# One gate-bias tile for two stages, a third split put behind the fourth normalisation, and a gate unit at the head of the attention stage

## The chip, the cores and the metric

The kernel runs on one core of one Trainium2 chip. The metric is the device time of one execution in microseconds (us), taken as the median of several runs. Engines are named as in the profile: PE is TensorE (PEld its weight loads, PEq its sequencer), DVE is VectorE, ACT is ScalarE, POOL is GpSimd, SP is SyncE, which here only issues DMAs and waits.

## What is computed

One layer of a hybrid decoder over 2048 tokens of width 1024. A normalised input is multiplied by one matrix of 40 column tiles of 128 (w_in). Tiles 0 to 15 feed three token mixers, tiles 16 to 39 are gate logits. Cut to what the change touches:

```python
h = layer_norm(x, ln_in_g, ln_in_b)
proj = h @ w_in
y_a = bg_a * conv3(cg_a * h_a)                                # short gated convolution
y_b = stick_breaking_attention(q, k, v)                       # 4 heads of 64
y_c = gelu(u_c) * (tril(w_s) @ layer_norm(gelu(v_c)) + b_s)   # chunks of 128 tokens
gates = sigmoid(gate_logits + b_gate)
merged = sum(gates[i] * (y[i] @ w_br[i]) for i in range(3))
h = layer_norm(alpha * h + merged @ w_o)
h = layer_norm(alpha * h + moe(h))                            # 16 experts, top 2 inside one group
```

## The kernel before

The work is a row of stages, each a block in which every engine has its own program; a stage begins when all engines have left the one ahead. Four stages matter here.

`norm_and_project` normalises the input, keeps its transpose in SBUF as a high and a low part (hT_hi, hT_lo) and makes column tiles 0 to 15. `gates_and_local_mixers` (names with gm_) makes the gate tiles 16 to 27 and beside them the convolution and the spatial gating. `attention_and_gates` (names with at_) makes the gate tiles 28 to 39 and beside them the attention. Merge, output projection and experts follow and are not touched.

**A gate unit** is one column tile of 128 by 512 tokens: 24 matmuls (`product_unit`, lines 68 to 70: 8 slices of the depth, each as high by high, high by low, low by high), then one sigmoid on ACT with the bias of that tile, then a store by SP. SP loads the weights of each tile, ACT makes the high part (line 54) and DVE the low part (line 60), one tile ahead.

**The gate stage** walks four blocks q of 512 tokens for the mixers; each block has 12 gate units, numbered v = 0 to 11, and the mixers' steps are hung on them by number. In PE's program the two kinds of steps are:

- the turn of a chunk (lines 663 and 664, four transposes) at v = 2, 4, 6, 8. It waits for the gelu of gm_vcT on ACT (line 626, ACT's work at v = 0) and for the difference gm_vT on POOL (line 568);
- the mix of a chunk (line 650, eight recorded matmuls) at v = 5, 7, 9, 11. It waits for the normalised chunk gm_vn, whose last step is on POOL (line 577).

A chunk's normalisation goes DVE (statistics, lines 714 to 719), POOL (power, line 573), DVE (line 726), POOL (lines 575 and 577). DVE does it behind its other work of the same v; at v = 0 that is the convolution (lines 686 to 697), nine steps that wait for three loads (line 505).

POOL has a second job in this stage. It splits chunks of other weights, and of the attention's q and k, into a high and a low part in DRAM (ps_raw, ps_pair): ACT makes the high part (`high_chunk`, line 129, at v = 1, 5 and 9), POOL the low part (line 583), and POOL then issues the store (line 586) and the next load (line 588). There are three such splits in a block, and POOL's order is written out by hand:

```python
for q in range(TT):
    difference(q)
    for k in range(CH):
        normalise(CH * q + k)
        if k < PER:
            split(PER * q + k)
```

TT is 4, CH is 4 and PER is 3, so split k follows normalisation k, and the fourth normalisation follows the third split.

At the stage's start SP issues the loads in a fixed order (lines 496 to 521): two for the v part, three for the convolution, then nine small ones, that of the gate biases (gm_b_gate, line 514) first among them. The nine small ones count on one semaphore, small_loaded, for which ACT, DVE and POOL all wait before they do anything with data.

**The attention stage** has its own tile of gate biases (at_b_gate, loaded at line 868) behind the first loads of q, k and dv. ACT waits for it before all else. PE begins with two scores (lines 1013 and 1014), which need q and k from DRAM, then makes gate units 0 and 1, then walks 42 steps of scores, transposes, gate quarters and values. ACT turns each score into a survival value (line 934), POOL masks it, DVE scans it (line 1087).

Of the kernel before, what the change touches and what calls it, by code (L numbers as in the profile page):

```python
# [10 lines left out]
F32 = mybir.dt.float32  # L11
# [3 lines left out]
P = 128  # L15
# [13 lines left out]
HA, BG, CG, Q, K, V, U_C, V_C, GATES = 0, 2, 4, 6, 8, 10, 12, 14, 16  # L29
COLS = 40  # L30
# [371 lines left out]
def gates_and_local_mixers(nc, sem, w_tiles, w_raw, w_hi, w_lo, w_loaded, w_high, w_split, b_gate, projT,  # L402
                           hT_hi, hT_lo, conv_w, sg_w, sg_b, sg_g, sg_bb,
                           dv_nat, v_last, yT, ident, ps, qk_split):

# [5 lines left out]
    PER = LOCAL_GATES // TT  # L411
# [6 lines left out]
    with ExitStack() as ctx:  # L418
        sb = lambda n, s, dt=F32: ctx.enter_context(nc.sbuf_tensor(n, s, dt))
        psum = lambda n, s, dt=F32: ctx.enter_context(nc.psum_tensor(n, s, dt))  # L420
        ot = sb("gm_out", [P, TT, NT])
        bg = sb("gm_b_gate", [P, COLS - GATES])
        conv_u = sb("gm_conv_u", [P, 2, HALO + NT])
# [19 lines left out]
        fT = psum("gm_fT", [P, 4, P])  # L443
        small_loaded = sem("gm_small_loaded")
        passed = sem.keep("passed")
        product_done = sem("gm_product_done")
# [41 lines left out]
        with nc.Block() as block:  # L488

            @block.sync  # L490
            def _(sp):
                def load_v(q):
                    cols = slice(q * NT, (q + 1) * NT)
                    if q > 0:
                        sp.wait_ge(turned, CH * q)
                    sp.dma_start(vcT[:], rows[:, V_C:V_C + 2, cols]).then_inc(v_loaded, 16)
                    sp.dma_start(vT[:, :, 1:], rows[:, V:V + 2, cols]).then_inc(v_loaded, 16)
# [9 lines left out]
                def load_u(q):  # L507
                    if q > 0:
                        sp.wait_ge(yc_stored, 16 * q)
                    sp.dma_start(uT[:], rows[:, U_C:U_C + 2, q * NT:(q + 1) * NT]).then_inc(u_loaded, 16)  # L510

                load_v(0)
                load_conv(0)
                sp.dma_start(bg[:], b_gate).then_inc(small_loaded, 16)
                sp.dma_start(wsT[:], sg_w).then_inc(small_loaded, 16)
# [4 lines left out]
                sp.dma_start(b_row[:], sg_bb.partition_broadcast(P)).then_inc(small_loaded, 16)  # L520
                sp.dma_start(cw[:], conv_w).then_inc(small_loaded, 16)
                for t in range(TT):
                    sp.sem_inc(stored[t], 16)
# [32 lines left out]
            def _(pool):  # L556
# [35 lines left out]
                nc.gpsimd.memset(vT[:, :, 0:1], 0.0).then_inc(halo_done, 1)  # L592
                pool.wait_ge(small_loaded, 9 * 16)

# [4 lines left out]
                for q in range(TT):  # L599
                    difference(q)  # L600
                    for k in range(CH):
                        normalise(CH * q + k)
                        if k < PER:
                            split(PER * q + k)
                pool.wait_ge(ps.stored, 16 * (N_CHUNKS + QK_CHUNKS + 1))

            @block.scalar
            def _(act):
                act.sem_inc(evacuated, TT)  # L609
                act.wait_ge(small_loaded, 9 * 16)  # L610
                for q in range(TT):
                    for v in range(UNITS):
                        g, t = PER * q + v // TT, v % TT
                        if t == 0:
                            high_weights(nc, act, w_raw, w_hi, w_loaded, w_high, (g + 1) % 2,
                                         (GATES + g + 1) // 2 + 1)
                        act.wait_ge(stored[t], 16 * g + 16)
                        act.wait_ge(product_done, TT * g + t + 1)
                        act.sem_inc(passed, 1)
                        nc.scalar.activation(ot[:, t], acc[:, t], ACT.Sigmoid, bias=bg[:, g:g + 1]  # L620
                                             ).then_inc(evacuated, 1)
                        if t == 1:
                            high_chunk(act, ps, FIRST_QK - 1 + g)
                        if v == 0:
                            act.wait_ge(v_loaded, 32 * q + 32)
                            nc.scalar.activation(vcT[:], vcT[:], ACT.Gelu_apprx_tanh).then_inc(gelu_v, 1)
                        if v == 2:
                            act.wait_ge(u_loaded, 16 * q + 16)
                            nc.scalar.activation(uT[:], uT[:], ACT.Gelu_apprx_tanh).then_inc(gelu_u, 1)
                        if v + 1 in turn_at:  # L630
                            chunk = CH * q + turn_at[v + 1]
                            if chunk > 0:
                                act.wait_ge(dv_stored, 16 * chunk)
                            act.wait_ge(turned, chunk + 1)
                            nc.scalar.copy(dv[:, :, 0], dv_ps[:, 0:H]).then_inc(dv_high, 1)
# [38 lines left out]
            def _(dve):  # L674
# [53 lines left out]

                dve.wait_ge(small_loaded, 9 * 16)
                dve.wait_ge(consts, 2)  # L730
# [13 lines left out]
def attention_and_gates(nc, sem, w_tiles, w_raw, w_hi, w_lo, w_loaded, w_high, w_split, b_gate, projT,  # L744
                        hT_hi, hT_lo, dv_nat, v_last, qk_split, yT, ident):

# [15 lines left out]
    QUARTERS = 4  # L762
# [22 lines left out]
    with ExitStack() as ctx:  # L785
        sb = lambda n, s, dt=F32: ctx.enter_context(nc.sbuf_tensor(n, s, dt))
        ps = lambda n, s, dt=F32: ctx.enter_context(nc.psum_tensor(n, s, dt))
        bg = sb("at_b_gate", [P, COLS - GATES])
        ot = sb("at_out", [P, GB, NT])
# [12 lines left out]
        consts = sem("at_consts")  # L802
        bg_loaded = sem("at_bg_loaded")
        q_loaded = [sem(f"at_q_loaded{i}") for i in range(QS)]
# [25 lines left out]
        with nc.Block() as block:  # L830

            @block.sync
            def _(sp):
# [33 lines left out]
                load_dv(0)  # L867
                sp.dma_start(bg[:], b_gate).then_inc(bg_loaded, 16)
                load_q(1)
# [57 lines left out]
            def _(act):  # L927
# [33 lines left out]

                act.wait_ge(bg_loaded, 16)
                survive(0)
                survive(1)
                for u in range(due(0) // QUARTERS):
                    gate_unit(u)
# [19 lines left out]
            def _(pe):  # L986
# [40 lines left out]
                def values(u):  # L1027
# [12 lines left out]
                    op.then_inc(av_done, 1)  # L1040

                scores(0)
                scores(1)
# [983 lines left out]
def hybrid_decoder_layer(nc, x, ln_in_g, ln_in_b, w_in, b_gate, conv_w, sg_w, sg_b, sg_ln_g, sg_ln_b,  # L2027
# [7 lines left out]
    dv_nat = scratch("dv_scratch", [S, 2 * W])  # L2035
# [6 lines left out]
    with ExitStack() as ctx:  # L2042
# [3 lines left out]
        with ExitStack() as phase:  # L2046
# [7 lines left out]
            weights = (w_raw, w_hi, w_lo, w_loaded, w_high, w_split)  # L2054
            v_last = phase.enter_context(nc.sbuf_tensor("v_last", [P, 2, TILES], F32))
            presplit = phase.enter_context(ExitStack())
            ps_raw = presplit.enter_context(nc.sbuf_tensor("ps_raw", [P, D], F32))
# [3 lines left out]
            gates_and_local_mixers(nc, sem, w_in, *weights, b_gate, projT, hT_hi, hT_lo, conv_w,  # L2061
                                   sg_w, sg_b, sg_ln_g, sg_ln_b, dv_nat, v_last, yT, ident, ps, qk_split)
            presplit.close()
            attention_and_gates(nc, sem, w_in, *weights, b_gate, projT, hT_hi, hT_lo, dv_nat, v_last, qk_split, yT,
                                ident)
        with nc.sbuf_tensor("w_br_raw", [P, 3 * W // P, D], F32) as w_br_raw:
# [58 lines left out]
```

## Time and profile before

| what | value |
|---|---|
| median of 3 runs | 2118.54 us (2117.54 to 2118.67) |
| the profiled execution, its own time | 2119.38 us |
| its span in the trace | 2117.9 us |
| mean granted clock of TensorE in it | 0.947 of 2.4 GHz |
| PE busy | 1868.4 us (88%) |
| DVE busy | 825.2 us (39%) |
| POOL busy | 569.9 us (27%) |
| ACT busy | 502.5 us (24%) |

In the trace the gate stage lasts from 438.4 to about 755 us and the attention stage from there to about 1234 us. Of the gate stage's 312 us PE is busy for 294.0 us, of the attention stage's 479 us for 459.9 us. A busy share is an average; what a stage's time depends on is read from the waits of the engine that is busy nearly all the time, here PE.

How to read the rows of a timeline further down: start in us, length in us, engine, line, operation, what it writes and what it reads, sizes, the count, and in brackets how long the engine stood idle before it and what ended that. One row can stand for several merged instructions. Matmuls are pipelined: the pitch from one start to the next is what a matmul takes, the length shown is longer.

### The profile page before, as it was taken

What the parts mean: (1) busy time and instruction counts of PE and PEld (TensorE: products, weight loads), DVE (VectorE), ACT (ScalarE), POOL (GpSimd) and SP (SyncE); (2) the same over time, 40 slices, a digit from 0 to 9 for tenths busy, and PEclk for the clock granted to TensorE, in tenths of its full rate; (3) what the DMA queues carried; (4) which work ended last, traced back from release to release, by engine and by line L of the source; (5) the groups of instructions that cost most, each with busy time, mean ns of one, the idle gap of its engine ahead of it and who ended that gap; (6) DMA issues with size and microseconds to landing.
All of it is one profiled execution on the core that took longest, in us unless ns stands there. A gap on an engine that the chain in (4) does not pass through costs nothing. (4 is left out here: it accounts for less than half of the span.)

```text
span 2117.9 us, 25191 instructions
## 1 busy us (share of the span) xinstructions
PE 1868.4 (88%) x8520; PEld 1490.7 (70%) x8521; DVE 825.2 (39%) x1230; ACT 502.5 (24%) x754; POOL 569.9 (27%) x529
## 2 busy tenths in 40 slices
PE   3799999969999979999999958877999539999996
PEld 3588888857877768877787846655888527666773
DVE  7701101022232226666566646764333302232322
ACT  2222222222332224444444421002111001011100
POOL 5613333322222301111102000002444332434443
PEclk9999999979999989999999979988999669999998
DMA  6646666656465441323222058894334371524410
GB/s 228 204 141 222 218 220 223 208 182 204 165 209 203 172 139 62 101 60 93 73 72 78 28 192 262 252 261 147 114 119 129 149 268 64 209 72 188 168 47 30
DMA packets 137517, 327.09 MB, mean 154 GB/s; under 512 B 17889, under 2 KB 43105, under 8 KB 127585
## 3 DMA queue, kind: packets, MB, share of 16 engines
q1 hardware_dynamic: 119024, 242.12, 34.2%
q0 software_dynamic: 18416, 83.96, 11.8%
q8 instruction: 46, 0.75, 0.2%
q14 instruction: 31, 0.25, 0.0%
HBM read 196.92 MB, written 130.69 MB: 155 GB/s over the span
## 5 line engine op out<-in xcount | busy, mean ns | idle before, releaser
L60 DVE TENSOR_TENSOR w_lo<-w_raw,w_hi 128x1024 fp32r<-128x1024 f32 x40 | 68.0, 1699 | 454.3 <-ACT w_hi L54 454.3
L68 PE MATMUL np_acc<-hT_hi,w_hi 128*128 128x512 f32 (+1 forms) x512 | 203.3, 397 | 4.4 <-DVE hT_lo L327 3.4
L69 PE MATMUL np_acc<-hT_lo,w_hi 128*128 128x512 f32 (+1 forms) x512 | 201.6, 394 | 0.0
L70 PE MATMUL np_acc<-hT_hi,w_lo 128*128 128x512 f32 (+1 forms) x512 | 201.4, 393 | 0.0
L1087 DVE TENSOR_TENSOR_SCAN at_s<-at_s 128x512 f32<-128x512 f32 (+3 forms) x160 | 175.1, 1095 | 66.5 <-POOL at_s L899 36.6
L68 PE MATMUL gm_acc<-hT_hi,w_hi 128*128 128x512 f32 x384 | 157.5, 410 | 15.7 <-ACTq L609 15.7
L69 PE MATMUL gm_acc<-hT_lo,w_hi 128*128 128x512 f32 x384 | 153.5, 400 | 0.0
L70 PE MATMUL gm_acc<-hT_hi,w_lo 128*128 128x512 f32 x384 | 152.6, 397 | 0.0
L68 PE MATMUL at_acc<-hT_hi,w_hi 128*128 128x512 f32 x384 | 152.0, 396 | 0.0
L70 PE MATMUL at_acc<-hT_hi,w_lo 128*128 128x512 f32 x384 | 151.5, 394 | 0.0
L69 PE MATMUL at_acc<-hT_lo,w_hi 128*128 128x512 f32 x384 | 151.4, 394 | 0.0
L1970 PE MATMUL ex_y<-dn_raw,ex_hT_sb 128*128 x304 | 133.7, 593 | 1.2 <-DVE ex_o L1993 1.2
L1935 PE MATMUL ex_gu<-gu_w,ex_xT_hi 128*128 x304 | 128.1, 421 | 5.1 <-DVE ex_xT_lo L1983 5.1
L1503 PE MATMUL mo_out<-mo_w_hi,mo_m_hi 128*128 128x512 f32 x256 | 103.4, 404 | 22.7 <-DVE mo_m_lo L1463 22.7
L135 POOL TENSOR_TENSOR ps_pair<-ps_raw,ps_pair 128x1024 fp32r<-128x1024 f32 x28 | 66.9, 2388 | 210.0 <-ACT ps_pair L129 210.0
L1091 DVE TENSOR_TENSOR at_b_lo<-at_t_ps,at_b_hi 128x512 fp32r<-128x512 f32 (+3 forms) x160 | 93.3, 603 | 72.7 <-ACT at_b_hi L941 72.5
L1283 PE MATMUL mb_acc<-mb_y_hi,mb_w_hi 128*128 128x512 f32 x192 | 80.2, 418 | 45.1 <-DVE mb_y_lo L1235 22.9
L1937 PE MATMUL ex_gu<-gu_w,ex_xT_hi 128*128 x304 | 120.1, 395 | 0.0
L1936 PE MATMUL ex_gu<-gu_w,ex_xT_lo 128*128 x304 | 120.0, 395 | 0.0
L68 PEld LDWEIGHTS np_acc<-hT_hi,w_hi 128*128 128x128 f32 x512 | 97.5, 190 | 25.9 <-issue 4.3
L941 ACT CAST at_b_hi<-at_t_ps 128x512 fp32r<-128x512 f32 (+3 forms) x160 | 79.7, 526 | 148.2 <-PE at_y_ps L1036 128.9
L70 PEld LDWEIGHTS np_acc<-hT_hi,w_lo 128*128 128x128 f32 x512 | 97.4, 190 | 20.4
(205 smaller groups left out, 3595.4 us busy)
## 6 DMA issues: line engine op xcount, KB each, us to landing
ex_split_scratch<-ps_pair POOLq DMA_DIRECT2D x32, 1024.0 KB, 5.4
gu_w<-ex_split_scratch SPq DMA_DIRECT2D x32, 1024.0 KB, 9.0
mb_gate<-projT_scratch SPq DMA_DIRECT2D x36, 768.0 KB, 8.3
w_raw<-w_in_in SPq DMA_DIRECT2D x40, 512.0 KB, 4.4
ps_raw<-gu_w_in POOLq DMA_DIRECT2D x32, 512.0 KB, 6.0
projT_scratch<-np_out SPq DMA_DIRECT2D x64, 256.0 KB, 2.4
projT_scratch<-gm_out SPq DMA_DIRECT2D x48, 256.0 KB, 2.5
projT_scratch<-at_out SPq DMA_DIRECT2D x48, 256.0 KB, 2.4
```

The source lines that it names most:

```text
L68: nc.tensor.matmul(out, w_hi[:, b, w], hT_hi[:, k, x], start=k == 0, stop=False)
L69: nc.tensor.matmul(out, w_hi[:, b, w], hT_lo[:, k, x], start=False, stop=False)
L70: last = nc.tensor.matmul(out, w_lo[:, b, w], hT_hi[:, k, x], start=False, stop=k == KT - 1)
L941: nc.scalar.copy(b_hi[:, u % RB, left(u):NT], t_ps[:, u % TB, left(u):NT]).then_inc(high_done, 1)
L1087: nc.vector.tensor_tensor_scan(x, x, x, start, ALU.mult, ALU.min).then_inc(scanned, 1)
L1091: nc.vector.tensor_tensor(b_lo[:, u % RB, left(u):NT], t_ps[:, u % TB, left(u):NT], f32(b_hi[:, u % RB, left(u):NT]), ALU.subtract).then_i ...
L1283: nc.tensor.matmul(out, w_hi[:, ik, c], y_hi[:, b, ik], start=k == 0, stop=False)
L1503: nc.tensor.matmul(o, m_hi[:, b, k], w_hi[:, k, x], start=k == 0, stop=False)
L1935: nc.tensor.matmul(gu_ps[:, c], xT_hi[:, i], w(0, cols), start=i == 0, stop=False)
L1936: nc.tensor.matmul(gu_ps[:, c], xT_lo[:, i], w(0, cols), start=False, stop=False)
L1937: last = nc.tensor.matmul(gu_ps[:, c], xT_hi[:, i], w(1, cols), start=False, stop=i == GUC - 1)
L1970: last = nc.tensor.matmul(y[:, c], hT_sb[:, e], w.rearrange("p o n -> p (o n)"), start=e == 0, stop=e == EG - 1)
```

## The change

Three edits.

1. The gate biases get one tile, bg, that lives through both stages. SP loads it as the first transfer of the gate stage, on a semaphore of its own, and ACT waits for that one alone; POOL and DVE wait for the eight small loads that are left. The three loads for the convolution go behind the small ones. The attention stage loads no biases and ACT waits for none there.
2. In POOL's program of the gate stage the third split of each block goes behind the fourth normalisation.
3. The attention stage begins with gate unit 0 on PE and on ACT, ahead of the first two scores; gate unit 1 stays behind them.

```diff
@@ gates_and_local_mixers @@
-        bg = sb("gm_b_gate", [P, COLS - GATES])
...
+        bg_loaded = sem("gm_bg_loaded")
...
+                sp.dma_start(bg[:], b_gate).then_inc(bg_loaded, 16)
                 load_v(0)
-                load_conv(0)
-                sp.dma_start(bg[:], b_gate).then_inc(small_loaded, 16)
                 sp.dma_start(wsT[:], sg_w).then_inc(small_loaded, 16)
...
                 sp.dma_start(cw[:], conv_w).then_inc(small_loaded, 16)
+                load_conv(0)
...
@@ POOL @@
-                pool.wait_ge(small_loaded, 9 * 16)
+                pool.wait_ge(small_loaded, 8 * 16)
...
                     for k in range(CH):
                         normalise(CH * q + k)
-                        if k < PER:
+                        if k < PER - 1:
                             split(PER * q + k)
+                    split(PER * q + PER - 1)
...
@@ ACT @@
                 act.sem_inc(evacuated, TT)
-                act.wait_ge(small_loaded, 9 * 16)
+                act.wait_ge(bg_loaded, 16)
...
@@ DVE @@
-                dve.wait_ge(small_loaded, 9 * 16)
+                dve.wait_ge(small_loaded, 8 * 16)
...
@@ attention_and_gates @@
-        bg = sb("at_b_gate", [P, COLS - GATES])
...
                 load_dv(0)
-                sp.dma_start(bg[:], b_gate).then_inc(bg_loaded, 16)
                 load_q(1)
...
@@ ACT @@
-                act.wait_ge(bg_loaded, 16)
+                gate_unit(0)
                 survive(0)
                 survive(1)
-                for u in range(due(0) // QUARTERS):
+                for u in range(1, due(0) // QUARTERS):
                     gate_unit(u)
...
@@ PE @@
+                gates(QUARTERS)
                 scores(0)
                 scores(1)
                 gates(due(0))
...
@@ hybrid_decoder_layer @@
+            bg = phase.enter_context(nc.sbuf_tensor("bg", [P, COLS - GATES], F32))
```

SP's program at the head of the gate stage. Names: gm_vcT and gm_vT are the v part, gm_conv_* the convolution's, w_raw the weights of the next tile. Before:

```order
L496 DMA gm_vcT<-projT_scratch 128x2x512
L497 DMA gm_vT<-projT_scratch 128x2x512
L505 DMA gm_conv_u<-projT_scratch 128x2x512
L505 DMA gm_conv_c<-projT_scratch 128x2x512
L505 DMA gm_conv_b<-projT_scratch 128x2x512
L514 DMA gm_b_gate<-b_gate_in 128x24
L515 DMA gm_wsT<-sg_w_in 128x512
L517 DMA gm_bias<-sg_b_in 64x128 x4
L519 DMA gm_g<-sg_ln_g_in 128x256
L520 DMA gm_b<-sg_ln_b_in 128x256
L521 DMA gm_cw<-conv_w_in 128x6
L47 DMA w_raw<-w_in_in 128x1024
```

And with the change:

```order
L512 DMA bg<-b_gate_in 128x24
L496 DMA gm_vcT<-projT_scratch 128x2x512
L497 DMA gm_vT<-projT_scratch 128x2x512
L514 DMA gm_wsT<-sg_w_in 128x512
L516 DMA gm_bias<-sg_b_in 64x128 x4
L518 DMA gm_g<-sg_ln_g_in 128x256
L519 DMA gm_b<-sg_ln_b_in 128x256
L520 DMA gm_cw<-conv_w_in 128x6
L505 DMA gm_conv_u<-projT_scratch 128x2x512
L505 DMA gm_conv_c<-projT_scratch 128x2x512
L505 DMA gm_conv_b<-projT_scratch 128x2x512
L47 DMA w_raw<-w_in_in 128x1024
```

The bias load went from sixth place to first, and the eight small loads from behind the convolution's three to ahead of them; the number of transfers is the same.

POOL's program at the end of the first full block (third and fourth chunk, then the next block's difference). Before:

```order
L573 TENSOR_TENSOR gm_mv<-gm_mv,gm_half 128x1
L575 TENSOR_TENSOR gm_vn<-gm_vn,gm_g 128x256
L577 TENSOR_TENSOR gm_vn<-gm_vn,gm_b 128x256
L583 TENSOR_TENSOR ps_pair<-ps_raw,ps_pair 128x1024
L586 DMA qk_split_scratch<-ps_pair 128x2048
L588 DMA ps_raw<-projT_scratch 128x1024
L573 TENSOR_TENSOR gm_mv<-gm_mv,gm_half 128x1
L575 TENSOR_TENSOR gm_vn<-gm_vn,gm_g 128x256
L577 TENSOR_TENSOR gm_vn<-gm_vn,gm_b 128x256
L561 COPY gm_vT<-v_last 128x2
L563 COPY v_last<-gm_vT 128x2x4
L568 TENSOR_TENSOR gm_vT<-gm_vT 128x2x512
```

And with the change:

```order
L573 TENSOR_TENSOR gm_mv<-gm_mv,gm_half 128x1
L575 TENSOR_TENSOR gm_vn<-gm_vn,gm_g 128x256
L577 TENSOR_TENSOR gm_vn<-gm_vn,gm_b 128x256
L573 TENSOR_TENSOR gm_mv<-gm_mv,gm_half 128x1
L575 TENSOR_TENSOR gm_vn<-gm_vn,gm_g 128x256
L577 TENSOR_TENSOR gm_vn<-gm_vn,gm_b 128x256
L583 TENSOR_TENSOR ps_pair<-ps_raw,ps_pair 128x1024
L586 DMA qk_split_scratch<-ps_pair 128x2048
L588 DMA ps_raw<-projT_scratch 128x1024
L561 COPY gm_vT<-v_last 128x2
L563 COPY v_last<-gm_vT 128x2x4
L568 TENSOR_TENSOR gm_vT<-gm_vT 128x2x512
```

The low part, its store and the next load went from ahead of the fourth normalisation to between it and the next block's difference. The same holds in all four blocks.

ACT's program at the head of the attention stage (line 54 is the high part of the next tile's weights, L934 or L932 a score's survival). Before:

```order
L926 UNCONDITIONAL_BRANCH
L934 ACTIVATE at_s<-at_z_ps 128x128
L934 ACTIVATE at_s<-at_z_ps 128x256
L54 CAST w_hi<-w_raw 128x1024
L959 ACTIVATE at_out<-at_acc,at_b_gate 128x512 x2
L934 ACTIVATE at_s<-at_z_ps 128x384
L934 ACTIVATE at_s<-at_z_ps 128x512
```

And with the change:

```order
L924 UNCONDITIONAL_BRANCH
L54 CAST w_hi<-w_raw 128x1024
L957 ACTIVATE at_out<-at_acc,bg 128x512
L932 ACTIVATE at_s<-at_z_ps 128x128
L932 ACTIVATE at_s<-at_z_ps 128x256
L957 ACTIVATE at_out<-at_acc,bg 128x512
L932 ACTIVATE at_s<-at_z_ps 128x384
L932 ACTIVATE at_s<-at_z_ps 128x512
```

One of the two gate sigmoids, with the cast, went ahead of the first two survivals. On PE the four matmuls of the first two scores went behind the first 24 gate matmuls in the same way.

## Rows read from the trace of the kernel before

**Rows 1.** Waits of PE from 425 to 1240 us: total us, times, longest
```profile
PE gm_fT L650 <- POOL gm_vn L577: 12.2, 4, 3.2
PE at_y_ps L1036 <- DVE at_b_lo L1091: 11.3, 9, 1.8
```

**Rows 2.** Timeline of SP, ACT, POOL and DVE, head of the gate stage
```profile
438.42 0.41 SPq L496 DMA_DIRECT2D gm_vcT<-projT_scratch  x1
...
446.21 0.43 SPq L521 DMA_DIRECT2D gm_cw<-conv_w_in  x1
...
451.67 1.05 ACT L54 CAST w_hi<-w_raw 128x1024 fp32r<-128x1024 f32 x1 [25.24 <-DMA gm_cw<-conv_w_in]
...
456.03 1.06 ACT L626 ACTIVATE gm_vcT<-gm_vcT 128x1024 f32<-128x1024 f32 x1
...
452.64 1.89 POOL L568 TENSOR_TENSOR gm_vT<-gm_vT 128x1024 f32<-128x1024 f32 x1 [0.15 <-POOL v_last L563]
...
452.85 2.77 DVE L60 TENSOR_TENSOR w_lo<-w_raw,w_hi 128x1024 fp32r<-128x1024 f32 x1 [44.64 <-ACT w_hi L54]
...
464.07 0.54 DVE L726 TENSOR_SCALAR gm_vn<-gm_vc_ps,gm_mv 128x256 f32<-128x256 f32 x1 [0.34 <-POOL gm_mv L573]
```

**Rows 3.** DMA issues from 425 to 480 us: count, KB each, us to landing
```profile
gm_conv_b<-projT_scratch SPq DMA_DIRECT2D x1, 512.0 KB, 8.5
...
gm_b_gate<-b_gate_in SPq DMA_DIRECT2D x1, 12.0 KB, 7.9
gm_cw<-conv_w_in SPq DMA_DIRECT2D x1, 3.0 KB, 5.4
```

**Rows 4.** Timeline of PE, head of the gate stage
```profile
438.60 0.77 PE L68 MATMUL gm_acc<-hT_hi,w_hi 128*128 128x512 f32 x1 [15.68 <-ACTq L609]
...
446.70 0.39 PE L70 MATMUL gm_acc<-hT_hi,w_lo 128*128 128x512 f32 x1
...
452.14 0.39 PE L70 MATMUL gm_acc<-hT_hi,w_lo 128*128 128x512 f32 x1
457.14 0.48 PE L663 MATMUL gm_vc_ps<-ident,gm_vcT 128*128 128x128 f32 x1 [4.61 <-ACT gm_vcT L626]
...
464.97 0.39 PE L70 MATMUL gm_acc<-hT_hi,w_lo 128*128 128x512 f32 x1
...
470.41 0.39 PE L70 MATMUL gm_acc<-hT_hi,w_lo 128*128 128x512 f32 x1
...
476.34 0.39 PE L70 MATMUL gm_acc<-hT_hi,w_lo 128*128 128x512 f32 x1
...
482.63 0.39 PE L70 MATMUL gm_acc<-hT_hi,w_lo 128*128 128x512 f32 x1
```

**Rows 5.** Timeline of DVE, POOL and PE, end of the first block
```profile
502.81 0.15 DVE L719 TENSOR_SCALAR gm_mv<-gm_mv 128x1 f32<-128x1 f32 x1
...
509.28 2.40 POOL L583 TENSOR_TENSOR ps_pair<-ps_raw,ps_pair 128x1024 fp32r<-128x1024 f32 x1 [17.38 <-ACT ps_pair L129]
...
512.51 0.39 PE L70 MATMUL gm_acc<-hT_hi,w_lo 128*128 128x512 f32 x1
...
516.08 1.02 PE L650 MATMUL gm_fT<-gm_wsT,gm_vn 128*64 128x128 f32 x8 [3.18 <-POOL gm_vn L577]
...
523.57 0.39 PE L70 MATMUL gm_acc<-hT_hi,w_lo 128*128 128x512 f32 x1
```

**Rows 6.** Timeline of POOL and PE, head of the second block
```profile
523.29 1.90 POOL L568 TENSOR_TENSOR gm_vT<-gm_vT 128x1024 f32<-128x1024 f32 x1
...
534.68 0.27 PE L663 MATMUL gm_vc_ps<-ident,gm_vcT 128*128 128x128 f32 x1
```

**Rows 7.** Timeline of SP and PE, head of the attention stage
```profile
755.17 2.37 SPq L840 DMA_DIRECT2D at_q<-qk_split_scratch  x4
...
761.66 0.45 PE L1013 MATMUL at_z_ps<-at_k,at_q 128*128 128x128 f32 x1 [12.27 <-DMA at_k<-qk_split_scratch]
...
774.86 0.34 PE L1013 MATMUL at_z_ps<-at_k,at_q 128*128 128x384 f32 x1
```

More of the change, by code:

```diff
@@ L403, in gates_and_local_mixers @@
                            hT_hi, hT_lo, conv_w, sg_w, sg_b, sg_g, sg_bb,
-                           dv_nat, v_last, yT, ident, ps, qk_split):
+                           dv_nat, v_last, yT, ident, ps, qk_split, bg):
     PER = LOCAL_GATES // TT
@@ L744, in attention_and_gates @@
 def attention_and_gates(nc, sem, w_tiles, w_raw, w_hi, w_lo, w_loaded, w_high, w_split, b_gate, projT,
-                        hT_hi, hT_lo, dv_nat, v_last, qk_split, yT, ident):
+                        hT_hi, hT_lo, dv_nat, v_last, qk_split, yT, ident, bg):
     SCALE = DH ** -0.5
@@ L802, in attention_and_gates @@
         consts = sem("at_consts")
-        bg_loaded = sem("at_bg_loaded")
         q_loaded = [sem(f"at_q_loaded{i}") for i in range(QS)]
@@ L2061, in hybrid_decoder_layer @@
             gates_and_local_mixers(nc, sem, w_in, *weights, b_gate, projT, hT_hi, hT_lo, conv_w,
-                                   sg_w, sg_b, sg_ln_g, sg_ln_b, dv_nat, v_last, yT, ident, ps, qk_split)
+                                   sg_w, sg_b, sg_ln_g, sg_ln_b, dv_nat, v_last, yT, ident, ps, qk_split, bg)
             presplit.close()
             attention_and_gates(nc, sem, w_in, *weights, b_gate, projT, hT_hi, hT_lo, dv_nat, v_last, qk_split, yT,
-                                ident)
+                                ident, bg)
         with nc.sbuf_tensor("w_br_raw", [P, 3 * W // P, D], F32) as w_br_raw:
```

## The prediction

> **What bounds the kernel now.** I read the page first: PE is busy for 88% of the span, the next engine for 39%, and the granted clock is full in most slices. So in the two stages that the change touches, the time is PE's work plus the stretches in which PE stands still, plus what the clock gives away behind such a stretch. The second view is therefore the table of PE's waits from 425 to 1240 us. It lists six kinds. Two are long waits at a stage's head (15.7 us [rows 4] and 12.3 us [rows 7]), one is the turn of the first chunk (4.6 us), four are mixes that wait for the last normalisation step on POOL, 12.2 us together, and nine are waits for at_b_lo on DVE inside the attention stage, 11.3 us together [rows 1]. The change leaves the last kind and the first stage head alone and aims at the other six waits. The third view is the timeline around each, to see what ends it and what PE's pitch is behind it.
>
> At the head of the gate stage nothing on ACT happens until gm_cw, the last of the nine small loads, has landed at 451.67; from there the high part, a sigmoid, a table load and the gelu run one behind another, the gelu from 456.03 to 457.09, and POOL's difference ends at 454.53 [rows 2]. PE had its last matmul of the second gate unit at 452.14 and did the turn at 457.14 [rows 4]. At the end of the first block POOL has all that the fourth normalisation needs from DVE at 502.96, but its program has the third split in front, and that split waits until 509.28 for its high part; PE's mix then comes at 516.08 in place of some 0.3 us after 512.51 [rows 5]. At the head of the attention stage SP issues the first load at 755.17 and PE's first score starts at 761.66 [rows 7].
>
> **The change part by part.**
>
> *The first turn.* What the wait costs is read from the last matmul ahead of it to the last one of the unit behind it: 452.14 to 464.97, 12.83 us. The next such stretch without a wait is 470.41 to 476.34, 5.93 us [rows 4]. The difference, 6.9 us, is 4.6 us of idle and 2.3 us of transposes and matmuls at the lower clock. Does all of it go? ACT waits for the bias load alone, now the first transfer. It then has the high part (1.05 us) and a table load done before gate unit 0 ends at about 447; sigmoid (0.7), table load (1.3) and gelu (1.06) end near 450.2, some 2 us before PE wants them at 452.4. POOL still needs the eight small loads. gm_cw is issued earlier by the three loads that go behind it, 1.7 us, so at 444.5 [rows 2]. It landed 5.4 us after its issue before, behind 2.5 MB of other loads; the bias load, as small, took 7.9 us there [rows 3]. With the same 5.4 us it lands at 449.9 and POOL's mask, copy and difference (2.82 us from 451.71 to 454.53) end at 452.7: 0.3 us of wait are left. But it now has 1.0 MB of v part and 0.6 MB of small loads in front of it and not 3.1 MB in all, so I expect it 1 to 2 us sooner, and no wait. I take 6.9, with 6.5 as the low end.
> The Trainium skill, DMA: Bandwidth & Descriptors, section Anatomy of one DMA, puts a fixed cost of about 2.0 us on a transfer, beside its bytes. As an estimate by that page gm_cw would land at about 446.9, POOL would end at 449.7 and the term would be the full 6.9; by the 5.4 us of the row it is 6.5.
>
> *The bias load in front* delays the v part by one issue, 0.8 us. The v part is wanted by the gelu at 449, some 9 us behind its issue, and that is longer than any load in [rows 3] took. *The convolution's loads* go about 6 us back in SP's queue. DVE wants them at the earliest after its own start and the low part of the weights, which took 2.77 us [rows 2]; now that is 449 to 452.7. The third load took 8.5 us from its issue [rows 3]; issued at 446.4 it lands at 451.5 (5 us, as loads do with less ahead of them) to 454.9. The convolution's nine steps and the statistics take 9.1 us from there to the end of line 726 at 464.61 [rows 2], so that ends at 461 to 464. PE's second turn, which waits for it, moves from 470.6 to 463.7. I cost it at nothing; its cover has shrunk from 6 us to between 2.7 us and none.
>
> *The third split.* DVE's statistics of the fourth chunk end at 502.96 [rows 5]. POOL's power (0.6), DVE's step (0.5), POOL's two steps (0.7 and 0.8) with the handovers end at about 506.3, and PE wants the mix at 512.8. So each of the four waits goes, with 6 us to spare. The idle is 12.2 us over the four [rows 1]. The lower clock behind them is the rest of 512.51 to 523.57, 11.06 us, against 476.34 to 482.63, 6.29 us, for the same steps without a wait [rows 4, 5]: 4.77 us, of which 3.18 is idle and 1.59 clock. Four times 1.59 is 6.4, and with the idle 18.6 us. Does the split get later? It waited for its high part until 509.28 in any case, and POOL is free at 506.3. So its low part, its 1 MB store, the next load of 0.5 MB, and the block's difference behind it on POOL's queue stay where they were. ACT's and SP's queues see no change.
> What is late next: PE comes to the next block's first turn 4.8 us sooner, at 529.9 in place of 534.68, while the v loads are issued when they were, relative to gate unit 10. POOL's difference ends at 525.19 [rows 6], so 4.7 us are left. The gelu goes with ACT's sigmoid of unit 0 and so with PE.
>
> *The head of the attention stage.* PE's first matmul of the gate stage came 0.18 us after SP's first issue [rows 2, 4]; by that PE starts gate unit 0 at 755.35, its weights having been split in the stage before. From cold, a first unit took 8.3 us (438.60 to 446.93) and one at the higher clock 5.44 (446.70 to 452.14) [rows 4]; the unit behind the first turn lost about 1.7 us to the clock, so from cold it is 7.2 to 8.3 us. Two scores (0.5) and gate unit 1 (5.44) follow. The third score then starts at 768.5 to 769.6, against 774.86 before [rows 7]: 5.3 to 6.4 us, and I take 5.8. The first q and k had landed by 761.66 and are wanted at 762.6 or later, with 1 us to spare. The survivals of the first two scores start some 1.5 us later than before, but the third score, for which they are wanted, is 5 us behind them. The removed bias load was 0.5 us of SP's issue time, behind loads that nobody waits for.
>
> **Sum.** 6.9 + 18.6 + 5.8 = 31.3 us. From the profiled execution's 2119.38 that gives 2088.1 us. The median of the runs lies 0.84 us below that execution, so the forecast is **2087.3 us**.
>
> **The rivals.**
>
> *The small loads are no earlier.* If gm_cw still lands at 451.67, because what sets it is how its tiny rows are fetched and not what lies in front, POOL's difference still ends at 454.53, PE waits 2.2 us, and the clock may fall behind it (up to 2.3). The first term is 2.4 to 4.7 and the time 2089.5 to 2091.8. For it speaks that 3 KB took 5.4 us [rows 3]; against it, that the load went out behind a full queue. Chance 0.13.
>
> *DVE is late at the second turn.* The convolution's loads or the low part slip, DVE's line 726 ends after 463.7, and PE stands there. With the third load at 8.5 us and the low part in its way the wait is up to 1.9 us, with the clock up to 4: 2088 to 2091.3. The low part of the weights took 2.77 us beside POOL's difference, and the cover that I worked out above is small. Chance 0.12.
> The Trainium skill, GPSIMD Engine Reference, Specifications, says that POOL shares its SBUF interfaces with VectorE, with contention where a VectorE instruction has two SBUF inputs. Line 60 is one, and it would meet the difference again.
>
> *The attention stage gives nothing back.* Its nine waits for at_b_lo [rows 1] show that the chain of survival, scan and low part only just keeps up. If the chain's later start makes PE stand at the first transposes, or PE cannot enter on a gate unit as early as I think, the 5.8 us are lost: 2093.1. Against it: scores three and four, which are the last to be scanned ahead of the transposes, move with PE. Chance 0.08.
>
> *Slower: POOL's queue at the block boundaries.* The next block's difference stands behind the third split. If the split slid, say because its high part came late on ACT, PE would wait at the next first turn. The cover is 4.7 us. A slide of s us at each of three boundaries costs s - 4.7 and up to 1.7 of clock; all that the rest gives is 31.3 us, so the kernel is slower from s of about 13.4 on, and at 15 us it would take some 2123. Against it: the split and both its issues take 3.6 us in all, and it starts when its high part is there, as before. Chance 0.01.
>
> *The change doesn't do what it says:* not to be seen in the order of instructions; it is in the rivals above, place by place.
>
> **How the numbers follow.** The forecast has 0.64, the rivals 0.13, 0.12, 0.08 and 0.01, and 0.02 are for something unseen. Around the forecast itself the unknown sizes are 0.4 us at the first turn, 0.5 either way in the attention stage, and the clock at the heads of the later stages: they start 31 us earlier, and a cold first unit has cost from 1.7 to 2.9 us more than one at full speed, so a few such starts move the time by 1 or 2 us either way. That makes 2085 to 2090; with the first two rivals 2084.5 to 2092.5. A measurement of this kernel can tell about 0.2%, 4.2 us, from no change. Every case but the last two is faster by far more than that: faster 0.97, within 0.02, slower 0.01.
>
> **What would show it.** In the new profile the list of PE's waits should have no entry for gm_vn on POOL and none for gm_vcT on ACT; PE's idle ahead of its first matmul of the attention stage should be about 6 us in place of 12.3, and that matmul a gate matmul; the gate stage should be 25.5 us shorter from PE's first to its last matmul. POOL's third split should still be released by ACT's high part. A wait of PE for gm_vT, gm_vn or gm_dv in the second to fourth gate unit would bear out one of the first two rivals. More waits for at_b_lo, or longer ones, would bear out the third. I would be wrong altogether if PE's idle merely moved to the next step.

## The result, and the profile after

The changed kernel took 2095.48 us (median of 4 runs, 2092.35 to 2098.51) against 2118.26 before: ratio 0.989, 95% interval [0.9874, 0.9906], so 20 to 27 us faster. The forecast was 2087.3 with a range up to 2092.5. The direction was right, the size was not: the time lies 3.0 us above the range, and about 8 us of the 31 are missing. A second set of runs of the same kernel, the entry "again" further down, gave 2096.28 against 2119.47, ratio 0.9884, [0.9868, 0.9899].

PE's waits in the changed kernel, 425 to 1240 us (total us, times, longest), where [rows 1] were read before:

```profile
PE gm_acc L68 <- ACTq L610: 15.9, 1, 15.9
PE at_y_ps L1034 <- DVE at_b_lo L1090: 11.3, 9, 1.8
PE at_acc L68 <- PEq L488: 5.8, 1, 5.8
PE gm_vc_ps L664 <- DVE gm_vn L727: 3.2, 3, 1.8
PE at_z_ps L1011 <- ACT at_s L932: 1.8, 2, 1.4
```

Of the six waits that the change aimed at five are gone, the four for gm_vn on POOL and the one for the gelu, and of the sixth, the 12.3 us at the head of the attention stage, 5.8 are left. Two waits are new. The turn of the third chunk now waits for DVE's line 727 in three blocks (3.2 us; in the profile of "again" 4.6), and one early score of the attention stage waits 1.4 us for ACT. (The merge's first matmul, which starts at 1230.99 now and started at 1256.35 before, has its 22.9 us of wait in both kernels; it falls into this stretch only because the merge begins earlier.) The page shows PE busy for 1862.8 us of a span of 2090.8, the mean granted clock at 0.953 in place of 0.947.

To see where time came and went, the span is cut at four of PE's starts: its first and last gate matmul of the gate stage, the third score, the first matmul of the merge. Each entry is the difference of two such rows of the trace (before: 749.00 - 438.60, 774.86 - 749.00, 1256.35 - 774.86).

| us | gate stage | to the third score | to the merge |
|---|---|---|---|
| before | 310.40 | 25.86 | 481.49 |
| changed, first profile | 288.58 | 19.66 | 483.22 |
| changed, second profile | 291.48 | 19.79 | 483.07 |
| what the forecast took | 284.9 | 20.1 | 481.5 |

The head of the gate stage had the length that was forecast, where [rows 2 and 3] were read before. Timeline of SP, ACT, POOL, DVE and PE, and the issues with their us to landing:

```profile
444.86 0.43 SPq L520 DMA_DIRECT2D gm_cw<-conv_w_in  x1
...
440.94 1.05 ACT L54 CAST w_hi<-w_raw 128x1024 fp32r<-128x1024 f32 x1 [13.61 <-DMA bg<-b_gate_in]
...
451.16 1.06 ACT L627 ACTIVATE gm_vcT<-gm_vcT 128x1024 f32<-128x1024 f32 x1
...
449.96 1.89 POOL L568 TENSOR_TENSOR gm_vT<-gm_vT 128x1024 f32<-128x1024 f32 x1 [0.15 <-POOL v_last L563]
...
453.05 0.27 PE L664 MATMUL gm_vc_ps<-ident,gm_vcT 128*128 128x128 f32 x1
...
462.46 0.54 DVE L727 TENSOR_SCALAR gm_vn<-gm_vc_ps,gm_mv 128x256 f32<-128x256 f32 x1 [0.34 <-POOL gm_mv L573]
...
464.41 0.27 PE L664 MATMUL gm_vc_ps<-ident,gm_vcT 128*128 128x128 f32 x1
...
gm_conv_b<-projT_scratch SPq DMA_DIRECT2D x1, 512.0 KB, 7.6
bg<-b_gate_in SPq DMA_DIRECT2D x1, 12.0 KB, 1.6
gm_cw<-conv_w_in SPq DMA_DIRECT2D x1, 3.0 KB, 3.0
```

gm_cw lands 3.0 us after its issue in place of 5.4, POOL's difference ends at 451.85, PE's first turn at 453.05 has no wait, and DVE's line 727 ends 1.4 us ahead of the second turn at 464.41. The first rival (small loads no earlier) and the second (DVE late at the second turn) are both out. The gelu had less room than was counted: it ends at 452.22, 0.8 us ahead of the turn, not some 2, because the table load of the sigmoid ahead of it started only at 447.86, when gate unit 0 was done, and not before that. The low part of the weights took 1.23 us (447.94 to 449.17) in place of 2.77; it was over before POOL's difference began at 449.96 and so did not run beside it again.

**Where the 3 us at the third chunk's turn come from.** The same five steps of the second block, before the change (POOL, SP, ACT, DVE, PE):

```profile
543.32 0.60 POOL L586 DMA_DIRECT2D qk_split_scratch<-ps_pair  x1 [0.30 <-POOL ps_pair L583]
...
548.69 0.71 SPq L538 DMA_DIRECT2D dv_scratch<-gm_dv  x1
...
553.04 0.37 ACT L635 CAST gm_dv<-gm_dv_ps 128x256 fp32r<-128x256 f32 x1 [4.75 <-DMA dv_scratch<-gm_dv]
...
557.16 0.54 DVE L726 TENSOR_SCALAR gm_vn<-gm_vc_ps,gm_mv 128x256 f32<-128x256 f32 x1 [0.35 <-POOL gm_mv L573]
...
558.25 0.27 PE L663 MATMUL gm_vc_ps<-ident,gm_vcT 128*128 128x128 f32 x1
```

and with it, with DVE's wait for the convolution's load ahead of them:

```profile
521.43 1.23 DVE L687 TENSOR_TENSOR gm_conv_u<-gm_conv_c,gm_conv_u 128x1024 f32<-128x1024 f32 x1 [5.49 <-DMA gm_conv_b<-projT_scratch]
...
534.80 0.60 POOL L586 DMA_DIRECT2D qk_split_scratch<-ps_pair  x1 [0.30 <-POOL ps_pair L583]
...
537.67 0.49 SPq L538 DMA_DIRECT2D dv_scratch<-gm_dv  x1
...
544.33 0.37 ACT L636 CAST gm_dv<-gm_dv_ps 128x256 fp32r<-128x256 f32 x1 [7.06 <-DMA dv_scratch<-gm_dv]
...
548.46 0.54 DVE L727 TENSOR_SCALAR gm_vn<-gm_vc_ps,gm_mv 128x256 f32<-128x256 f32 x1 [0.36 <-POOL gm_mv L573]
...
549.15 0.30 PE L664 MATMUL gm_vc_ps<-ident,gm_vcT 128*128 128x128 f32 x1 [1.76 <-DVE gm_vn L727]
```

There is one gm_dv tile. ACT may write the second chunk's high part into it only when the first chunk's store has landed; behind that on ACT's queue stands the high part of the next weights (line 54), behind that on DVE's queue the low part and the second chunk's statistics, and PE's third turn waits for their end. The chain from ACT's row to the end of DVE's takes 4.7 us in both kernels. What changed is the landing, read as the start of ACT's row, which waits for nothing else: 4.35 us after SP's issue before (548.69 to 553.04), 6.66 after. The store of the split (1 MB) and the next load (0.5 MB) were issued 5.4 us ahead of it before and 2.9 us ahead of it now, because PE comes to unit 3 sooner while POOL's first split is tied to the convolution, and that to its loads. And the cover was small all along: before the change DVE's row ends at 557.70 and PE turns at 558.25, 0.55 us later. The sum closes: the store lands 2.31 us later after its issue, the cover takes 0.55 of that, and the rest is the wait of 1.76 us. In the third and fourth block the store lands 2.89 and 3.12 us later, the covers were 2.18 and 2.37 us, and PE waits 0.72 and 0.74.

**The attention stage**, SP, ACT and PE, where [rows 7] were read before:

```profile
734.32 0.76 PE L68 MATMUL at_acc<-hT_hi,w_hi 128*128 128x512 f32 x1 [5.82 <-PEq L488]
...
747.77 0.34 PE L1011 MATMUL at_z_ps<-at_k,at_q 128*128 128x384 f32 x1
...
749.94 7.17 SPq L862 DMA_DIRECT2D projT_scratch<-at_out  x3
...
756.07 0.69 ACT L957 ACTIVATE at_out<-at_acc,bg 128x512 f32<-128x512 f32 x1 [5.30 <-DMA projT_scratch<-at_out]
...
757.06 0.41 PE L1011 MATMUL at_z_ps<-at_k,at_q 128*128 128x384 f32 x1 [1.36 <-ACT at_s L932]
```

PE enters on the gate matmul at 734.32 and has the third score at 747.77, 13.45 us later; the forecast had 13.2 to 14.3. But SP issues the store of gate unit 0 only behind 23 load instructions for q, k and dv and one of weights, at 749.94 (the row merges it with the next two stores), and it lands some 6 us later. ACT's sigmoid of unit 2 reuses that buffer and waits, and the survivals stand behind it.

### The profile page after: what moved, and what is told of

It reads as the page before. It is cut to its first block and busy times, and to the rows that moved or that the text cites. A ratio compares the mean times of both kernels' runs of the same rounds, so it can differ in the third digit from the quotient of the medians.

```text
span 2090.8 us, 25189 instructions
## 1 busy us (share of the span) xinstructions
PE 1862.8 (89%) x8520; PEld 1484.5 (71%) x8521; DVE 823.4 (39%) x1230; ACT 502.5 (24%) x754; POOL 572.2 (27%) x529
## 5 line engine op out<-in xcount | busy, mean ns | idle before, releaser
L1502 PE MATMUL mo_out<-mo_w_hi,mo_m_hi 128*128 128x512 f32 x256 | 103.2, 403 | 22.9 <-DVE mo_m_lo L1462 22.9
L1282 PE MATMUL mb_acc<-mb_y_hi,mb_w_hi 128*128 128x512 f32 x192 | 80.6, 420 | 42.6 <-DVE mb_y_lo L1234 22.9
```

The lines of the kernel that those rows point to most:

```text
L1282: nc.tensor.matmul(out, w_hi[:, ik, c], y_hi[:, b, ik], start=k == 0, stop=False)
L1502: nc.tensor.matmul(o, m_hi[:, b, k], w_hi[:, k, x], start=k == 0, stop=False)
```

## The experiments

All times are medians; a ratio is to the kernel before on the same chip (medians 2119.47, 2120.0 and 2119.42 us in the three groups).

**The kernel again**

> The changed kernel itself, once more. In its first profile (2092.35 us, 27.0 less than the profiled run of before) every wait that the change aimed at is gone, and two kinds are new: PE's turn of the third chunk in blocks 2 to 4 waits for DVE's line 727 (3.2 us in all), behind a store of gm_dv that lands 6 us after its issue in place of 4; and in the attention stage ACT waits 5.3 us for the store of gate unit 0, so that a score comes 1.4 us late. Theory A (both new waits hang on when a DMA lands, and that differs from run to run): this profile shows the same two kinds with other lengths, the runs spread over 3 us or more again, median 2093 to 2097. Theory B (the first runs were scattered by chance, the waits are fixed): runs within 1.5 us of one another, near 2092.4.

2096.28 us, ratio 0.9884. The two new waits are there again with other lengths: 2.49, 0.30 and 1.85 us at the third turns, 1.32 in the attention stage. The kernel before spread over 2116.5 to 2121.9 in its 19 runs beside these, though, so a spread of 5 us is no mark of the change: that part of theory A is not borne out. Theory B, with its spread of 1.5 us, is out as well (2091.86 to 2097.26).

**Each edit alone.** Edit 1 (no diff beyond that of the change), edit 2, edit 3:

> Edit 1 alone (one bias tile loaded first, the convolution's loads behind the small ones, no bias load in the attention stage). Both theories: the wait at the first turn goes, 6.9 us less, 2111.5. Theory A: PE's stops at the block ends still give the DMAs their time, so no new wait and a spread of about 1 us as in the kernel before. Theory B says the same here. If DVE were late at the second turn (rival 2 of the prediction): a wait there and 2113 or more.

> Edit 2 alone (the third split behind the fourth normalisation). Working of the prediction: 18.6 us less, 2099.8. Theory A: the next block's first units come 4.8 us sooner while its loads are issued when they were, so the new wait at the third chunk's turn is here too, in blocks 2 to 4: 14 to 17 us less in all, 2101.5 to 2104.5, with a spread of 2 us or more. Theory C (the new waits come from edit 1 or 3): 18.6 us less, no wait at the third chunk's turn, spread about 1 us.

> Edit 3 alone (gate unit 0 at the head of the attention stage; the bias tile is shared, but in the gate stage loads and waits are as before). Working of the prediction: 5.8 us less, 2112.6. Theory A: ACT waits for the store of gate unit 0, which stands behind 15 loads in SP's queue, and 1 to 2 us are given back: 2113.5 to 2115, spread about 1 us. Theory C for this stage: no such wait, 2112.6.

Edit 3 alone keeps the old loads and waits at the gate stage:

```diff
+                sp.dma_start(bg[:], b_gate).then_inc(small_loaded, 16)
...
+                act.wait_ge(small_loaded, 9 * 16)
```

| edit | us | ratio, interval | gate stage | to the third score | to the merge |
|---|---|---|---|---|---|
| 1 | 2113.85 | 0.9975 [0.9965, 0.9985] | 303.99 | 26.20 | 481.76 |
| 2 | 2106.92 | 0.9941 [0.9928, 0.9955] | 298.39 | 26.40 | 481.72 |
| 3 | 2117.32 | 0.9988 [0.9979, 0.9997] | 309.94 | 19.32 | 486.28 |

Edit 1 gives 6.4 us in the gate stage (6.9 forecast) and 5.6 in the medians; its 2113.85 us is above the 2111.5 expected, but the wait at the second turn by which the rival would have got there is not in its profile. Edit 2 gives 12.0 in place of 18.6, and its profile has the new wait by itself, PE from 425 to 1240 us:

```profile
PE gm_vc_ps L664 <- ACT gm_vcT L627: 4.6, 1, 4.6
PE gm_vc_ps L664 <- DVE gm_vn L727: 4.5, 3, 2.6
```

Theory C falls, though theory A had the size too small: 2106.92 lies above its 2101.5 to 2104.5. Edit 3's 2117.32 lies above both theories (2112.6, and 2113.5 to 2115), because the new wait costs more than the 1 to 2 us that theory A gave it. It gives 6.5 us up to the third score and 4.8 back behind it: ACT waits 6.6 us for the store of unit 0, PE 2.7 us, and six matmuls behind that run at the pitch of 0.43 us. The three alone add up to 5.6 + 12.6 + 2.2 = 20.3 us, the whole gives 23.2; the difference is mostly what edit 3's wait costs, 4.8 us there and 1.6 in the whole.

**A second buffer for gm_dv**

```diff
+        dvs = [dv[:], conv_b[:, 0].bitcast(F32R).rearrange("p (h b d) -> p h b d", h=H, b=2)]
...
-                            if chunk > 0:
-                                act.wait_ge(dv_stored, 16 * chunk)
+                            if chunk > 1:
+                                act.wait_ge(dv_stored[chunk % 2], 16 * (chunk // 2))
```

> The changed kernel with a second buffer for gm_dv (odd chunks use the convolution's third tile, which is free between the convolution and the next block's load), so that ACT's high part of one chunk no longer waits for the store of the chunk ahead. Theory A: PE's waits at the third chunk's turn (4.6 us of idle in the second profile of the changed kernel) go with what the clock loses behind them; from PE's first to its last matmul of the gate stage 285 us in place of 288.6 and 291.5, the run 4 to 6 us faster than the changed kernel, about 2091. Rival D (DVE is late at that turn because its convolution began late on its loads, and the dv store only looks like the releaser): waits and time as in the changed kernel.

2090.0 us, ratio 0.9857 [0.984, 0.9873]. The third turns wait no more, and the gate stage is 284.51 us, within half a microsecond of what the forecast's sum makes of it. Rival D falls: the convolution begins as late as in the changed kernel, and nobody waits.

**The block's loads one unit earlier**

```diff
-                        if v == UNITS - 2 and q + 1 < TT:
+                        if v == UNITS - 3 and q + 1 < TT:
```

> The changed kernel with the next block's v and convolution loads issued one gate unit earlier (5.4 us). Theory A: the convolution ends before the first turn's statistics are wanted, POOL's first split of a block and its 1 MB store come some 5 us earlier, so the dv store behind them is no longer in their way: waits at the third chunk's turn gone or under 0.5 us each, 4 to 6 us faster than the changed kernel. Rival D says the same. Rival E (the dv store is slow because of the convolution's store and the weight load issued right behind it on SP's queue): these stay where they are, so the waits stay, 2095 to 2097.

2090.61 us, ratio 0.986 [0.9844, 0.9877]; gate stage 285.27; of the waits at the third turn 0.2 us are left, once. Rival E falls: what SP issues behind the dv store is unchanged. POOL's split store did not come 5 us earlier, as was expected: it is issued 4.4 to 4.9 us ahead of the dv store in place of 2.9 to 3.5, and that was enough.

**The convolution's store later**

```diff
-                        if v == 3:
+                        if v == 6:
                             sp.wait_ge(conv_chain, CONV_STEPS * (q + 1))
```

> The changed kernel with the convolution's store (0.5 MB, issued right behind the dv store at unit 3) put at unit 6. Rival E: the first dv store of each block lands sooner, and the waits at the third chunk's turn shrink to under a third, 3 to 5 us faster than the changed kernel. Theory A (what is in the way is POOL's split store, issued 3 us ahead of the dv store): the waits stay, 2095 to 2097, the gain under 1.5 us.

2093.75 us, ratio 0.9879 [0.9862, 0.9895]; waits of 1.71 and 1.18 us at the third turn, gate stage 287.74. The time settles little: it is 1.7 to 2.5 us below the two medians of the changed kernel (3.1 to 3.5 us if each is taken against the kernel before beside it), where theory A allowed under 1.5 and rival E wanted 3 to 5, and the intervals overlap. The waits are far from the third that rival E gave them, and the dv store is the sharper witness: in the second block it lands 6.62 us after its issue, against 6.66, in the third and fourth 4.69 and 6.08, against 5.62 and 5.64. So the convolution's store is not what holds it up in the second block; that a share of the wait hangs on it in the third is possible and not shown.

**The first split of a block made thin.** This kernel leaves out most of three of the 41 split chunks, so it does not compute the layer; it is for the profile alone.

```diff
+                    thin = g > 0 and g % PER == 0
+                    c = slice(0, 64) if thin else slice(0, D)
-                    pool.dma_start(split_target(n), f32(ps.pair[:])).then_inc(ps.stored, 16)
+                    pool.dma_start(split_target(n)[:, :, c], f32(ps.pair[:, :, c])).then_inc(ps.stored, 16)
```

> The changed kernel with POOL's first split of blocks 2 to 4 made thin: its store and the load behind it move 64 of 1024 columns, so 0.1 MB in place of 1.5 MB stand ahead of the dv store; all instructions stay. Left out are most of three of the 41 split chunks (they are filled by three copies in the first block, which disturb that block alone). Theory A: the dv store of units 3 in blocks 2 to 4 lands within 4 us, ACT waits under 4 us for it in place of 5.6 to 7.8, and the waits at the third chunk's turn are gone there; from PE's first to its last matmul of the gate stage 285 to 286 us if the first block is undisturbed, about 4 us faster than the changed kernel. Rival G (the dv store is slow because it starts late or because of what follows it on SP's queue, not because of the split): ACT's waits stay at 5.6 to 7.8 us and the turn's waits stay.

ACT's waits for the dv store in blocks 2, 3 and 4 (they were 7.06, 6.02 and 6.04 us in the changed kernel):

```profile
547.88 0.37 ACT L645 CAST gm_dv<-gm_dv_ps 128x256 fp32r<-128x256 f32 x1 [4.74 <-DMA dv_scratch<-gm_dv]
...
616.71 0.37 ACT L645 CAST gm_dv<-gm_dv_ps 128x256 fp32r<-128x256 f32 x1 [2.95 <-DMA dv_scratch<-gm_dv]
...
687.30 0.37 ACT L645 CAST gm_dv<-gm_dv_ps 128x256 fp32r<-128x256 f32 x1 [2.91 <-DMA dv_scratch<-gm_dv]
```

PE waits at none of the three third turns. This is the direct reading: with 0.1 MB in place of 1.5 ahead of it, the dv store lands as it did before the change. The convolution begins as late as in the changed kernel (its wait in block 2 is 5.81 us, against 5.49) and what follows on SP's queue is the same, so rival G falls. Four profiles side by side, blocks 2, 3 and 4:

| kernel | POOL's split store issued ahead of the dv store, us | dv store, issue to landing, us |
|---|---|---|
| before | 5.4, 5.4, 5.4 | 4.35, 2.73, 2.52 |
| changed | 2.9, 3.5, 3.2 | 6.66, 5.62, 5.64 |
| loads one unit earlier | 4.4, 4.5, 4.9 | 5.09, 3.57, 3.07 |
| thin split | 2.6, 3.6, 3.5 | 4.34, 2.55, 2.51 |

Two things stay open: whether it is POOL's store or its next load, as both were made thin at once, and why block 2 needs 4.3 us even so, where under 4 was expected. The time as a whole, 2098.49 us, and the gate stage, 291.00, say nothing, as the three filling copies make PE wait 4.2 us in the first block.

**The store of gate unit 0 ahead of the later loads**

```diff
-                for x in range(1, KS):
+                load_k(1)
+                load_dv(1)
+                gate_unit(0)
+                for x in range(2, KS):
                     load_k(x)
                     load_dv(x)
```

> The changed kernel with SP issuing the weight load and the store of gate unit 0 ahead of the loads of the third to fifth part of k and dv in the attention stage. Theory A: ACT's 5.3 us wait for that store and PE's 1.4 us wait for the fourth score go, and the time from the third score to the first matmul of the merge falls from 483.1 to 481.5; 1.5 to 2 us faster than the changed kernel, about 2094. Rival F (the attention stage loses those 1.7 us at its second step whatever SP does, since scans come later relative to PE): 483 again, no gain.

2092.97 us, ratio 0.9873 [0.9856, 0.9889]; third score to merge 481.53 us. The intervals of this and the changed kernel overlap; the stage's length is the sharper witness. The store is out at 744.84, and neither ACT's wait for it nor the 1.4 us of PE is in the profile:

```profile
744.84 0.43 SPq L862 DMA_DIRECT2D projT_scratch<-at_out  x1
```

Rival F falls.

**Both repairs, and all three**

> The second gm_dv buffer and the early store of gate unit 0 together. Theory A: gate stage 284.5 us from PE's first to last matmul, 19.6 to the third score, 481.5 from there to the merge; that is 4 us less than dv2 alone in the attention stage, about 2086.5. If the two new waits were one (a fixed loss that moves on), 2090.

> The same and the block's loads one gate unit earlier. Theory A: nothing waits for those loads once gm_dv has two buffers, so the same as both, within 1 us. Should the time move by 2 us or more, the loads matter in a way that theory A lacks.

Both: 2087.66 us (2086.5 expected), ratio 0.9852 [0.9838, 0.9865], stages 284.45, 20.54 and 481.40. All three: 2087.28 us, 0.9849 [0.9836, 0.9862], stages 284.46, 19.76 and 481.62. Each repair gives its own stage back with the other in place, and the early loads add nothing once gm_dv has two buffers. PE's waits with both, 425 to 1240 us:

```profile
PE gm_acc L68 <- ACTq L613: 15.6, 1, 15.6
PE at_y_ps L1042 <- DVE at_b_lo L1098: 11.3, 9, 1.8
PE at_acc L68 <- PEq L489: 5.8, 1, 5.8
PE at_z_ps L1019 <- ACT at_s L940: 0.4, 1, 0.4
PE gm_vc_ps L669 <- POOL gm_vT L571: 0.3, 1, 0.3
```

The 0.3 us for gm_vT stand at the first turn of the stage, at 451.66: POOL's difference ended 1.2 us ahead of that turn in the changed kernel and just too late here. These two versions beat the kernel before and the changed one; between them no difference can be told.

## Why the prediction was right and wrong, by its steps

- **The first turn, 6.9 us: right.** Edit 1 alone gives 6.4. gm_cw was taken to land 1 to 2 us sooner after its issue than before; it landed 2.4 us sooner. The gelu's room was read too large, 2 us where 0.8 were left; that the term held in spite of it is in part luck. The Trainium skill, DMA: Bandwidth & Descriptors, section Anatomy of one DMA, has a fixed cost of about 2.0 us beside the bytes, fitted to transfers that GpSimd issues. SP issued both loads here, and the trace has 3.0 us for gm_cw behind a queue and 1.6 for the bias load in front of it, one on either side of that figure.
- **The third split's own order: right.** In the first block POOL stood free for 3.4 us ahead of the split at 503.02 and was released by ACT's high part, and no mix waits:

```profile
503.02 2.40 POOL L583 TENSOR_TENSOR ps_pair<-ps_raw,ps_pair 128x1024 fp32r<-128x1024 f32 x1 [3.40 <-ACT ps_pair L129]
```

With the second gm_dv buffer the gate stage is within half a microsecond of the forecast's sum, so the 18.6 us of idle and clock did leave the mixes.
- **"What is late next" behind the third split: this step failed.** It looked at the next block's first turn, found 4.7 us of cover (nothing waits there, as it said) and stopped. Two turns on, the cover was 0.55 us in the second block and some 2.3 in the others, and what used it up is not that PE came 4.8 us sooner, since most of the chain to that turn moved with PE, but the landing of the dv store, 2.3 to 3.1 us slower. The sentence that ACT's and SP's queues see no change was wrong as well: SP's dv store moved with PE while POOL's split moved less, and so the two were under way together. It costs 3.7 us in the first profile and 6.6 in the second, against the 284.9 us that the forecast implied, for 3.2 and 4.6 us of shown idle; the gm_dv buffer gives it all back.
- **The head of the attention stage, 5.8 us: right in size** (6.2 and 6.1 in the two profiles) **and a wait behind it put at nothing.** I counted the removed bias load as behind loads that nobody waits for, and did not ask when ACT would want unit 0's output buffer back. The new wait costs 1.6 to 1.7 us in the changed kernel, 4.0 with the second gm_dv buffer (485.48) and 4.8 in edit 3 alone. The third rival had the place and a reason that does not hold: the waits for at_b_lo are 11.3 us in nine, as before.
- **Sum.** 31.3 forecast. Taking the second set of runs, 23.2 were measured; of the 8.1 missing, its profile shows 6.6 in the gate stage and 1.6 behind the third score. With both repairs the kernel is at 2087.66 us, 31.8 us below the kernel before beside it.
- **The slower rival** had POOL's queue sliding at the block's boundary; it did not slide.

The wait of PE for unit 0's store is 1.3 us long in one version and 2.7 in another, and the landing of the store accounts for it: in the seven profiles that have the wait, PE's idle is the time from the third score to ACT's row behind the store, less 6.93 to 6.95 us (changed 8.30 and 1.36, second gm_dv buffer 8.87 and 1.94, edit 3 alone 9.62 and 2.69). What stays open is why the store is issued 1.3 to 2.8 us behind the third score and takes 6.1 to 6.8 us; no run took the loads in front of it apart.

## What to carry to other kernels

When the engine that sets the time is let go sooner, list the cover of every wait in the period that follows, not only of the next: here the one that broke stood two turns, or four gate units, further with 0.55 us of room in one block and some 2.3 in two, and it could be read in the trace of before as the end of DVE's row against PE's start. Then ask of each link of the chain to that wait with which engine it moves. A transfer that is issued in step with the fast engine and one that is issued in step with another engine's chain slide against each other, and a single buffer turned the slower landing into a wait of two engines. The first store of the attention stage stood behind all the loads that its queue was given ahead; an engine that comes to such a store sooner needs it issued sooner.

## What the runs showed of the hardware that I had not expected

Short stops of PE differ in what they do to the clock. The stop of 2.64 us in edit 2's second block was followed by seven matmuls at a pitch of 0.43 us, the granted clock being 0.50 from 556 to 559 us, which is the lower of its two levels, 1.2 GHz:

```profile
554.98 0.30 PE L664 MATMUL gm_vc_ps<-ident,gm_vcT 128*128 128x128 f32 x1 [2.64 <-DVE gm_vn L727]
...
557.30 0.63 PE L70 MATMUL gm_acc<-hT_hi,w_lo 128*128 128x512 f32 x1
...
558.58 0.63 PE L70 MATMUL gm_acc<-hT_hi,w_lo 128*128 128x512 f32 x1
```

The stop of 1.94 us in the attention stage with the second gm_dv buffer, which ended at 752.55, had five rows at full pitch behind it and the lower clock only then (granted clock 0.94 from 752 to 754 us, 0.50 from 754 to 756), down to a gate matmul at 756.82. That of 1.76 us in the changed kernel had the full clock, 0.23 us from matmul to matmul, throughout, and so had one of 1.85 us in the profile of "again". So the cost of a wait here is its idle and some 0.3 us more (the three in the changed kernel add 4.1 us to the gate stage, against the kernel with two gm_dv buffers, for 3.2 of idle), and where the clock fell an estimated 1 to 2 us beside it: in the attention stage with the second gm_dv buffer 4.0 us were lost for a stop of 1.94.
